# Three layer norms with their inverse root on GpSimd, and one gate tile's product moved

**Profiler page.** How to read it: one execution, slowest core, us unless ns; L and a number is a source line. 1 busy time by engine, 2 the same in 40 slices (tenths; PEclk the granted TensorE clock), 3 DMA queues, 4 the chain that set the end, 5 groups by cost and what they waited for, 6 DMA issues and landing times.

```text
span 475.3 us, 7895 instructions; the slowest of 8 cores (471.9 to 475.3 us)
## 1 busy us (share of the span) xinstructions
PE 454.1 (96%) x3148; PEld 417.0 (88%) x3148; DVE 331.5 (70%) x468; ACT 245.9 (52%) x441; POOL 128.3 (27%) x99
## 2 busy tenths in 40 slices
PE   7679999999999999999999999999999999999893
PEld 3669999889789889989988988998998999999893
DVE  1585866479879578597767948866567356989844
ACT  2653654246635425544554562463357426999732
POOL 0410432010620211251211034121101324799613
PEclk9997999999999999999999999999999999999898
DMA  7999971144195020259120046602008867887501
GB/s 220 324 329 332 288 274 45 60 135 161 50 291 192 1 88 1 82 172 308 61 88 2 1 132 204 240 1 90 1 0 229 283 186 248 256 244 234 162 2 44
DMA packets 20345, 72.05 MB, mean 152 GB/s; under 512 B 2642, under 2 KB 3538, under 8 KB 20180
## 3 DMA queue, kind: packets, MB, share of 16 engines
q1 hardware_dynamic: 20308, 71.54, 47.2%
HBM read 71.01 MB, written 0.52 MB: 150 GB/s over the span
## 4 chain that ended last, share of the span: by engine, by line
PE 81%; DVE 7%; DMA 4%; POOL 3%; issue 2%; ACT 1%; SPq 1%; POOLq 0%; DVEq 0%; ACTq 0%
PE keep_ps L353 23%; PE keep_ps L344 23%; PE keep_ps L1215 14%; PE keep_ps L393 7%; PE keep_ps L431 4%; DMA st_early_unit<-in_w_shift 4%; PE keep_ps L361 3%; PE keep_ps L501 2%; PE keep_ps L420 2%; POOL cf_prod L1167 2%; PE keep_ps L1218 1%; DVE at_prob L884 1%; DVE cf_conv L1679 1%; DVE at_h_lo L855 1%; DVE at_k_s L907 1%
## 5 line engine op out<-in xcount | busy, mean ns | idle before, releaser
L353 PE MATMUL keep_ps<-at_wv_hi,at_h_hi 128*128 128x256 f32 x320 | 91.9, 287 | 0.0
L353 PE MATMUL keep_ps<-at_wv_lo,at_h_hi 128*128 128x256 f32 x320 | 90.3, 282 | 0.0
L353 PE MATMUL keep_ps<-at_wv_hi,at_h_lo 128*128 128x256 f32 x320 | 90.3, 282 | 0.0
L666 ACT ACTIVATE at_prob<-keep_ps,at_peak 79x1280 f32<-79x1280 f32 x32 | 42.4, 1326 | 80.6 <-DVE at_peak L867 45.1
L867 DVE TENSOR_REDUCE at_peak<-keep_ps 79x1 f32<-79x1280 f32 x32 | 47.4, 1485 | 50.8 <-PE keep_ps L393 50.8
L353 PEld LDWEIGHTS keep_ps<-at_wv_hi,at_h_lo 128*128 128x128 f32 x320 | 61.8, 193 | 0.0
L353 PEld LDWEIGHTS keep_ps<-at_wv_hi,at_h_hi 128*128 128x128 f32 x320 | 60.7, 190 | 0.4
L353 PEld LDWEIGHTS keep_ps<-at_wv_lo,at_h_hi 128*128 128x128 f32 x320 | 60.7, 190 | 0.0
L799 POOL TENSOR_SCALAR at_prob<-at_prob,at_weight 79x1280 f32<-79x1280 f32 x16 | 21.3, 1333 | 142.2 <-DVE at_weight L876 141.9
L344 PE MATMUL keep_ps<-at_h_hi,at_wk_hi 128*128 128x512 f32 (+1 forms) x192 | 49.4, 366 | 7.1 <-DVE at_h_lo L855 4.0
L344 PE MATMUL keep_ps<-at_h_hi,at_wk_lo 128*128 128x512 f32 (+1 forms) x192 | 48.2, 360 | 0.0
(11 more groups left out here) (204 smaller groups left out, 846.9 us busy)
## 6 DMA issues: line engine op xcount, KB each, us to landing
cf_unit<-in_w_f SPq DMA_DIRECT2D x40, 512.0 KB, 5.6
at_unit<-in_mod_t SPq DMA_DIRECT2D x32, 512.0 KB, 8.4
at_unit<-in_w_f SPq DMA_DIRECT2D x16, 512.0 KB, 4.2
sx_x<-in_x_t SPq DMA_DIRECT2D x8, 640.0 KB, 17.2
at_kv_raw<-in_w_k SPq DMA_DIRECT2D x8, 512.0 KB, 9.3
at_kv_raw<-in_w_v SPq DMA_DIRECT2D x8, 512.0 KB, 5.1
at_unit<-in_w_scale SPq DMA_DIRECT2D x6, 512.0 KB, 17.8
at_unit<-in_w_shift SPq DMA_DIRECT2D x4, 512.0 KB, 15.2
```

Of the source, the lines that this page charges most:

```text
L353: last = nc.tensor.matmul(out, h[:, kt, tok], w[:, kt // 4, cols], start=(kt == 0 and part == 0), stop=(kt == KT - 1 and part == 2))
L666: nc.scalar.activation(prob_of(g, s), score_banks(g, s), ACT.Exp, bias=peak[0:QROWS, s:s + 1], accum_out=total[0:QROWS, s:s + 1]).then_inc ...
```

**Starting point.**

| what | us |
|---|---|
| time, median of 3 runs | 477.89 (476.13 to 477.9) |
| the profiled execution's own time | 477.11 |
| its span, slowest core (core 4) | 475.3 |
| spans of the 8 cores | 471.9 to 475.3 |
| PE busy | 454.1 (96%) |
| DVE busy | 331.5 (70%) |
| ACT busy | 245.9 (52%) |
| POOL busy | 128.3 (27%) |

**Task.**

```python
def layer_norm(x, g, b):
    mu = mean(x); var = mean(square(x - mu))
    return (x - mu) * rsqrt(var + 1e-5) * g + b

def conformer_conv_mixer(h, ...):
    a, g, z = split(h @ w_in, 3)
    y = a * sigmoid(g)
    y = depthwise_conv_centered(y, dw_w, dw_b)      # 31 taps
    y = silu(layer_norm(y, ln_g, ln_b))             # the second norm
    return (y * silu(z)) @ w_out

x  = layer_norm(ALPHA * x + gate0 * attention(...), ln_g[0], ln_b[0])   # the first norm
h  = x * (1 + scale1) + shift1
x  = layer_norm(ALPHA * x + gate1 * conformer(h), ln_g[1], ln_b[1])     # the last norm
```

**Patch.** At the three norms the variance is stored with the epsilon added, and GpSimd raises it to the power of minus one half in one instruction; ScalarE's root, VectorE's reciprocal and ScalarE's table loads for the root are gone. GpSimd's instruction stands in its program just ahead of its subtraction of the mean. In ORDER the gate tile z 6 stands ahead of the step ("mean", 7) instead of behind it. The order of the weight loads stays the same.

```diff
-             ("z", 5), ("mean", 7), ("z", 6), ("z", 7)]
+             ("z", 5), ("z", 6), ("mean", 7), ("z", 7)]
...
         mean_square(shift_sq[:], ps[:, 3, 0:WIN], shift_ready, shift_done)
-        act.wait_ge(set_done, 2)
-        act.wait_ge(var_done, 1)
-        nc.scalar.activation(rstd[:], var[:], ACT.Sqrt, bias=eps[:]).then_inc(std_done, 1)
+        load_table(0, ACT.Sigmoid)
         copy_mean(shift[:], ps[:, 3, 0:WIN], centred, shift_done)
-        load_table(0, ACT.Sigmoid)
...
         gates(0)
-        load_table(1, ACT.Sqrt)
         square(KT - 1)
         mean_square(own_shift_sq, ps[:, 5, 0:OWN], cshift_ready, cshift_done)
-        act.wait_ge(cvar_done, 1)
-        nc.scalar.activation(own_rstd, own_var, ACT.Sqrt, bias=eps[:]).then_inc(cstd_done, 1)
-        load_table(2, ACT.Silu)
...
-        load_table(3, ACT.Sqrt)
...
         mean_square(own_shift_sq, ps[:, 5, 0:OWN], fshift_ready, fshift_done)
-        act.wait_ge(fvar_done, 1)
-        nc.scalar.activation(own_rstd, own_var, ACT.Sqrt, bias=eps[:]).then_inc(fstd_done, 1)
...
+        nc.gpsimd.memset(minus_half[:], -0.5).then_inc(half_set, 1)
+        pool.wait_ge(half_set, 1)
...
+        def inverse_root(to, of, came, done):
+
+            pool.wait_ge(came, 1)
+            n = to.shape[-1]
+            nc.gpsimd.tensor_tensor(to, of, minus_half[:, 0:1].broadcast_to([P, n]), ALU.pow).then_inc(done, 1)
+
-        def centre_half(x, by, n, copied, root, done):
+        def centre_half(x, by, n, copied, done):
 
             pool.wait_ge(copied, 2)
-            pool.wait_ge(root, 1)
...
-        centre_half(res, shift[:], WIN, shift_done, std_done, centred_pool)
+        inverse_root(rstd[:], var[:], var_done, rstd_done)
+        centre_half(res, shift[:], WIN, shift_done, centred_pool)
...
-        centre_half(conv, own_shift, OWN, cshift_done, cstd_done, ccentred_pool)
+        inverse_root(own_rstd, own_var, cvar_done, crstd_done)
+        centre_half(conv, own_shift, OWN, cshift_done, ccentred_pool)
...
-        centre_half(last_row, own_shift, OWN, fshift_done, fstd_done, fcentred_pool)
+        inverse_root(own_rstd, own_var, fvar_done, frstd_done)
+        centre_half(last_row, own_shift, OWN, fshift_done, fcentred_pool)
...
-            nc.vector.tensor_sub(out_var, mean_sq, by_sq).then_inc(done, 1)
+            nc.vector.scalar_tensor_tensor(out=out_var, in0=mean_sq, scalar=EPS, in1=by_sq, op0=ALU.add,
+                                           op1=ALU.subtract).then_inc(done, 1)
...
-        dve.wait_ge(std_done, 1)
-        nc.vector.reciprocal(rstd[:], rstd[:]).then_inc(rstd_done, 1)
...
-        dve.wait_ge(cstd_done, 1)
-        nc.vector.reciprocal(own_rstd, own_rstd).then_inc(crstd_done, 1)
...
-        dve.wait_ge(fstd_done, 1)
-        nc.vector.reciprocal(own_rstd, own_rstd).then_inc(frstd_done, 1)
```

More of the change, by code:

```diff
@@ L1108, in conformer @@
         eps = m.sb("eps", [P, 1])
-        note = m.sb("note", [P, 4])
+        note = m.sb("note", [P, 1])
+        minus_half = m.sb("minus_half", [P, 1])
+        half_set = m.sem("half_set")
         cols = m.sb("cols", [P, 5, KT])
@@ L1125, in conformer @@
             "o_ready res_done res_summed half_ready pivoted dev_summed shift_ready sq_done sq_summed var_ready")
-        (shift_done, var_done, std_done, rstd_done, centred, centred_pool, scaled, h1_done, x1_done) = m.sems(
-            "shift_done var_done std_done rstd_done centred centred_pool scaled h1_done x1_done")
+        (shift_done, var_done, rstd_done, centred, centred_pool, scaled, h1_done, x1_done) = m.sems(
+            "shift_done var_done rstd_done centred centred_pool scaled h1_done x1_done")
         raw_done, raw_ready, mix_done = m.sems("raw_done raw_ready mix_done")
@@ L1130, in conformer @@
             "c_ready z_ready sig_done masked zs_done glu_done mult_done pool_done prod_done conv_done")
-        (chalf_ready, slot_done, cpivoted, csq_done, cshift_ready, cvar_ready, cshift_done, cvar_done, cstd_done, crstd_done,
+        (chalf_ready, slot_done, cpivoted, csq_done, cshift_ready, cvar_ready, cshift_done, cvar_done, crstd_done,
          ccentred, ccentred_pool, cscaled, silu_done, cgated, cgated_pool) = m.sems(
-            "chalf_ready slot_done cpivoted csq_done cshift_ready cvar_ready cshift_done cvar_done cstd_done crstd_done "
+            "chalf_ready slot_done cpivoted csq_done cshift_ready cvar_ready cshift_done cvar_done crstd_done "
             "ccentred ccentred_pool cscaled silu_done cgated cgated_pool")
@@ L1136, in conformer @@
             "f_ready f_res f_summed fhalf_ready fpivoted fdev_summed fshift_ready fsq_done fsq_summed fvar_ready")
-        (fshift_done, fvar_done, fstd_done, frstd_done, fcentred, fcentred_pool, fscaled, fin_done, fin_pool, fin_dve) = m.sems(
-            "fshift_done fvar_done fstd_done frstd_done fcentred fcentred_pool fscaled fin_done fin_pool fin_dve")
+        (fshift_done, fvar_done, frstd_done, fcentred, fcentred_pool, fscaled, fin_done, fin_pool, fin_dve) = m.sems(
+            "fshift_done fvar_done frstd_done fcentred fcentred_pool fscaled fin_done fin_pool fin_dve")
         own_shift, own_shift_sq, own_var, own_rstd = shift[:, 0:OWN], shift_sq[:, 0:OWN], var[:, 0:OWN], rstd[:, 0:OWN]
```

**After the run.** Slower: a run takes 16.2% more time than it did.

The changed kernel took 554.84 us (median; 554.02 to 555.89) against 477.68 before: a ratio of 1.1619, 95% interval 1.1586 to 1.1652. That is 77 us more, and far outside the predicted range.

A forecast was written before the change was run, and what follows sets the result against it. It took the VectorE-TensorE handover around the second norm, and root and reciprocal at the norms, as limiting. Gains of 1.3 + 0.3 + 0.2 = 1.8 us from 477.68 gave 476.0 us, range 473.4 to 480.6.

The forecast's parts named there:

- The cost of the power: At each norm, GpSimd's one power over 128 or 158 elements was estimated at 1.0 us, possibly 0.5 to 1.5.
- the pessimistic case: The power takes 3 us, each norm loses 1.5 us or more, time about 480.5; slower by over 0.5% had 0.24.
- The gate tile: At the second norm, the seventh gate tile fills TensorE's 1.72 us wait; output product starts earlier, 1.3 us on slowest core.
- Root and reciprocal: At each norm, 1.4 to 1.6 us become one power, counted as 0.3 us at the first norm, 0.2 in the tail.
- The clock after a long wait: At the second norm, only the existing 0.50 clock just after TensorE's 1.72 us wait was read; no longer wait was counted.

**Why the prediction was wrong.**

The main cause: GpSimd's power is slow. On 128 x 158 elements it took 25.5 us and on 128 x 128 twice 20.7 us, 67.0 us in all, at three places where every engine soon waits for its result. With nothing changed but the operation, a multiplication on the same operands in the same place, the instruction took 0.40 to 0.45 us and the kernel 478.42 us instead of 554.84 (its norms then lack their inverse root). The operation is thus shown as the cause, with all that follows from its length.

The whole 77.2 us between the slowest core before and the slowest after, both counted from the start of the first norm's variance to the end (79.7 and 156.9 us), divides so:

- 65.8 us: the powers' own time beyond that of three multiplications (67.0 less 1.2);
- 0.1 us: the rest of the change, as far as the kernel with multiplications shows it (79.8 us, 79.7 before);
- 2.4 us: what a core whose convolution ran at full clock (core 7) shows beyond this (148.0 us in all). It lies behind TensorE's first wait, from which TensorE came back at a granted clock of 0.50: core 7 took 77.5 us from the first variance to the last convolution tile, against 49.9 with multiplications and 25.1 for the power;
- 8.9 us: what the slowest core (core 1) takes beyond that one (156.9 less 148.0), with 0.81 granted in the convolution and after. Of it 2.7 us fell before the last convolution tile, 4.0 between this tile and the second norm's variance, and 2.3 in the output product and the last means.

The moved gate tile has a part in the 4.0 us. On core 1 TensorE was behind: it made two gate tiles in 4.27 us ahead of the last mean, while the last convolution tile lay ready for most of that time. In the old order one of the two, 2.1 us, would have come after the mean, in TensorE's wait of 21.8 us for the second norm. So on the slowest core the move added about 2.1 us; this is an estimate from these rows, as no run put the power with the old order.

The last two terms of the list are waits of TensorE that cost again once they are over. With TensorE kept busy by idle products through both waits, all eight cores kept 1.00 in the convolution, and the slowest took 143.6 us from the same point, 13.3 less than in the changed kernel, although the powers lasted as long. That is 2.0 more than the 11.3 of the two terms. Of these 2.0 us 1.3 are the half-speed start of the output product, which the kernel with multiplications had too: from its start to the last norm's variance it took 16.6 us with the idle products and 17.9 with the multiplications.

That stopping and starting again brings the 0.81 is what these runs bear out, and the finding for all eight cores rests on one execution. What decides how many cores it hits is not the length of the stop alone. After 24.7 us without work at the first norm two, four or six of eight cores had it in the changed kernel (counted by their mean clock in three of the four executions), and two of eight with the power at the first norm alone. With a filling that left 4.9 us of waiting on every core, four of eight still fell, and six by their mean clock in a second execution. Which cores it hits, or why always two neighbours alike, stays open.

On that third clock the Trainium skill, page "TensorE: Matmul & The Clock Gate", section "Seeing it yourself", states a peak-current limiter that takes the clock to 13/16. The 0.81 in these traces is that ratio. By that page a whole die goes there once three of its cores run dense matmuls. Here cores 4 and 5 showed 0.81 and cores 6 and 7 of the same die 1.00 in the same 10 us, and in the kernel before all eight cores had a mean clock of 0.98 or more over a span in which TensorE was busy for 96% on the slowest of them. The measurement decides.

Step by step:

**The cost of the power** was taken from GpSimd's plain subtraction (1.26 us for 512 elements) as 0.5 to 1.5 us, likeliest 1.0. This step failed, by a factor of twenty. The two sizes give the slope: (25.53 - 20.73) / 30 = 0.160 us per element of the free dimension; the multiplication's is (0.45 - 0.40) / 30 = 0.0017. The time of one operation said nothing of another's on this engine, and even the pessimistic case, 3 us and 480.5, was guessed from no row. The direction of that case, each norm passing its loss on, was right: the wait at the first norm went through the whole convolution.

**The gate tile was to be worth 1.3 us.** Moved ahead of the last mean it was to fill TensorE's 1.7 us wait for the last convolution tile and let the output product start sooner. So it did: the product started 1.26 us sooner than on the five cores, the slowest among them, whose clock had fallen behind that wait. On the other three it started no sooner. But the tile move alone measured 1.0015 of the time before (0.9993 to 1.0037), no gain. The step that failed is that the earlier start would last to the end. The same hole of TensorE opened again, 1.98 us wide, ahead of the output product. On six of eight cores the clock fell to 0.50 behind it instead of behind the old one; the 1.26 us was given back, and 0.4 more, inside the product.

**Root and reciprocal, 1.4 to 1.6 us per norm, were to be worth 0.3 us at the first norm and 0.2 at the last with a power of 1.0 us.** With a multiplication of 0.4 us in their place, and so with more to gain, the first norm gave 0.1 us (49.9 us from its variance to the last convolution tile, 50.0 before) and the last 0.3 (7.2 us from its variance to the end, 7.5 before). At the second norm the output product started 4.77 us after the last convolution tile, against 4.66 with the tile moved and root and reciprocal kept: 0.1 lost. What was missed is that VectorE and GpSimd did not do two-input work side by side. At the last norm VectorE's subtraction took 1.49 us instead of 0.41 while GpSimd's 1.41 us subtraction ran. Before, the reciprocal covered most of that stretch, and it was not held up till the end of GpSimd's work. So of the 0.95 us by which VectorE's first multiplication came sooner there, 0.69 was lost again. On this the Trainium skill, page "SBUF — State Buffer", section "Who interferes with whom", says that a VectorE instruction with two SBUF inputs contends with a GpSimd instruction that reads SBUF; by the page's summary for kernel authors, the one that issues second waits until the first is finished. The trace agrees: GpSimd's subtraction started 0.21 us ahead of VectorE's, which ended 0.29 us after it, about its own undisturbed length of 0.41. It is read from the traces; no run took the overlap away alone.

**The clock after a long wait** was not in the sum at all, though the half-speed stretch after the 1.7 us wait had been read. It was read as a cost of the present waits only, and not asked of what a long wait would add.

Apart from all this, the forecast of 476.0 us was 0.4% under the time before, while the largest chance, 0.43, was given to a gain of over 0.5%.

**What to carry to other kernels.**

An operation whose cost no row shows has to be measured by itself before it goes on a chain: one instruction of 128 x 128 on GpSimd was between 0.4 and 20.7 us, by its operation alone. A wait of TensorE that is moved can cost its clock at the new place again, as on six of eight cores here, so filling a hole pays only where no other one opens behind it. Work put ahead of a step to fill a wait delays that step where the wait is gone: the moved tile did so on the slow cores. And an instruction that looks removable may be hiding another engine's hold on a shared path: look at what ran beside it before counting its time as gained.

**What was not expected of the hardware.**

- GpSimd's power of two fp32 tensors: 20.7 us for 128 x 128 and 25.5 us for 128 x 158, 0.160 us per column of 128 partitions; the multiplication 0.40 and 0.45 us.
- After TensorE had stood still for 24.7 us it restarted at a granted clock of 0.50, and on six of eight cores then held 0.81 from 440 us through the rest of the convolution, though it was busy without a break. In other executions two or four cores show the lower clock. With no stop it held 1.00 on all eight (one execution).
- VectorE's reciprocal ended 0.56 us ahead of the GpSimd subtraction that it overlapped, while a two-input VectorE subtraction beside such a one stretched from 0.41 to 1.49 us and ended after it.
